# Hybrid decoder layer: the value product of four heads replaced by token sums of h

### What is the reference?

```python
h = rmsnorm(x, norm_pre_mix[l])                      # (1, 512, 1024)
xa, ga, q, fz, vi, og, gate_a, gate_b = jnp.split(h @ w_in[l], split_idx, axis=-1)   # each (.., 1024)
ya = rg_lru(causal_dwconv(xa, ...), ...) * gelu(ga)
# hgrn2(q, fz, vi, lb), per head of 128 channels:
f = lb + (1.0 - lb) * sigmoid(fz); log_f = log(f); k = (1.0 - lb) * sigmoid(-fz)
q_t = qc * exp(g_cum); k_t = kc * exp(-g_cum); k_dec = kc * exp(g_last - g_cum)
att = where(causal, q_t @ k_t.T, 0.0); o_intra = att @ vc
o = q_c @ s;  s = s * d_c[..., None] + kd_c.T @ v_c
ob = o_intra + o_inter
ob = ob * rsqrt(mean(ob * ob, -1) + EPS) * hg_norm_g[l]      # per head
yb = ob * silu(og)
mix = sigmoid(gate_a) * (ya @ w_branch_a[l]) + sigmoid(gate_b) * (yb @ w_branch_b[l])
x = x + rmsnorm(mix @ w_out[l], norm_post_mix[l])
# then rmsnorm, w_up (1024 x 5632), convolution, gelu gate, w_down (2816 x 1024), rmsnorm
```

### Which lines change?

The heads are split into DIRECT (0, 1, 2, 7) and JOINT (3 to 6). v0 now holds the direct heads; their outputs are made as before, with the own keys in the last 66 rows of the last token tile (k_last, a mask with base LAST) so that no v_own is needed. For the joint heads no v is made. Their scores (512 x 66 each) are kept in a_joint; after P7 the normalised window, kept as h_tok with tokens in the partitions, is multiplied by the scores of all four heads (264 columns), which gives h_sum (1024 x 264) in eight products over two banks, and each head's columns of h_sum then go through its 128 columns of v's weights in float32 (joint_outputs). ScalarE copies h_sum out of the banks. The v1 weights are loaded raw, after gBb, and are not split. The ring of raw slots has 8 slots; the slots R_V, R_H and R_H2 join it after v1b. The four joint heads' norm is made at once. The heads' order in og, v and w_branch_b is permuted on the host. The diff, cut to its core:

```diff
--- before.py
+++ after.py
...
-RING = 7
+RING = 8
 PARTS = 2
 
 
-SLOTS = [["gaa", "gab"], ["oga"], ["ogb"], ["v1"], ["gAa", "gAb"], ["gBa"], ["gBb"], []]
+SLOTS = [["gaa", "gab"], ["oga"], ["ogb"], ["gAa"], ["gAb"], ["gBa"], ["gBb"], ["v1"]]
+
+
+DIRECT = [0, 1, 2, 7]
+JOINT = [3, 4, 5, 6]
+HEAD_AT = DIRECT + JOINT
+JW = len(JOINT) * M
...
-SPLIT = [n for n, name in enumerate(TILES) if name[0] in "vP"]
+SPLIT = [n for n, name in enumerate(TILES) if name[0] == "P" or name[:2] == "v0"]
...
-        v_tm = new("v_tm", [P, HEADS, NT, P])
-        x_in = at("x_in", [P, NT, D], F32, off_v)
+        x_in = new("x_in", [P, NT, D])
+        h_tok = x_in
+        off_vt = top[0]
+        v_tm = new("v_tm", [P, KT, NT, P])
+        junk = at("junk", [P, D], F32, off_vt)
...
         a_pre = new("a_pre", [P, NT, M])
+        a_joint = new("a_joint", [P, NT, len(JOINT), M])
+        o_sq_joint = f_t[:, 0:JW]
+        h_sum = at("h_sum", [P, KD, len(JOINT), M], F32, off_h)
...
         o_p = bank[B_S][:, 2 * P:2 * P + M]
         o_sum = bank[B_R][:, 0:M]
+        h_acc = [bank[b][:, 0:JW] for b in (B_OWN, B_HALO)]
+        o_joint = bank[B_FZ][:, 0:JW]
+        o_sum_joint = bank[B_XA][:, 0:JW]
...
-                elif slot == R_V:
-                    sp.wait_ge(o_done, HEADS // 2)
+                elif slot in (R_V, R_H, R_H2):
+                    sp.wait_ge(tile_done, TILE["v1b"] + 1)
                 elif slot in (R_PART0, R_PART0_TOO):
                     sp.wait_ge(tile_done, TILE[f"P{HEADS - 2}"] + 1)
-                elif slot in (R_PART1, R_PART1_TOO, R_H, R_H2, R_H3, R_H4):
+                elif slot in (R_PART1, R_PART1_TOO, R_H3, R_H4):
                     sp.wait_ge(tile_done, LAST_P + 1)
...
                     pool.wait_ge(att_done, j)
-                    pool.wait_ge(o_done, j)
                 G.tensor_tensor(q_in[:, 0:MID], q_fm[:, j, 0:MID], rx[:, 0:MID], ALU.mult).then_inc(in_ready, 1)
                 G.tensor_tensor(q_in[:, MID:M], q_fm[:, j, MID:M], xx[:, MID:M], ALU.mult).then_inc(in_ready, 1)
-                G.tensor_tensor(k_in[:, 0:MID], k_t[:, PRE:PRE + MID], xx[:, 0:MID], ALU.mult).then_inc(in_ready, 1)
-                G.tensor_tensor(k_in[:, MID:M], k_t[:, PRE + MID:T], rx[:, MID:M], ALU.mult).then_inc(in_ready, 1)
+                G.tensor_tensor(k_last[:, LAST:LAST + MID], k_t[:, PRE:PRE + MID], xx[:, 0:MID], ALU.mult).then_inc(in_ready, 1)
+                G.tensor_tensor(k_last[:, LAST + MID:P], k_t[:, PRE + MID:T], rx[:, MID:M], ALU.mult).then_inc(in_ready, 1)
                 G.tensor_tensor(q_pre[:, :], q_fm[:, j, :], pq[:, :], ALU.mult).then_inc(in_ready, 1)
...
+                A(v_tm[:, :, t, :], bank[B_OWN + t % 2][:, :].rearrange("p (h c) -> p h c", c=P), ACT.Copy)\
-
-            def v_end(g):
-
-                act.wait_ge(own_read, READ[f"v{g}.{NT - 1}"])
-                act.dma_start(v_own[0:M, HALF * g:HALF * g + HALF].rearrange("p (h c) -> p h c", c=P),
-                              v_tm[LAST:P, KT * g:KT * g + KT, NT - 1, :]).then_inc(v_moved, 16)
...
+            def o_joint_out():
+                act.wait_ge(tile_done, TILE["v1b"] + 1)
+                A(o_f_joint, o_joint, ACT.Copy).then_inc(o_read, 1)
+                act.wait_ge(o_read, O_ALL)
+                A(o_sq_joint, o_f_joint, ACT.Square).then_inc(o_squared, 1)
+
+            def o_joint_log():
+                act.wait_ge(o_summed, O_ALL)
+                A(o_rs_joint, o_sum_joint, ACT.Ln, bias=col(eps_col, 0), scale=1.0 / P).then_inc(o_ln, 1)
+
+            def h_sum_copy(k):
+                act.wait_ge(h_sum_done, k + 1)
+                A(h_sum[:, k, :, :].rearrange("p a b -> p (a b)"), h_acc[k % 2], ACT.Copy).then_inc(h_sum_read, 1)
...
-                if j == 3:
-                    split_hi(TILE["v1b"])
-                if j:
+                if 0 < j < KT:
                     o_log(j - 1)
+                if j:
                     root(j - 1)
                 if j == 5:
-                    o_root(0)
+                    o_root(0, KT - 1, KT - 1)
+                if j == HEADS - 1:
+                    h_sum_copy(0)
...
+            h_sum_copy(1)
+            h_sum_copy(2)
+            h_sum_copy(3)
             gates(HEADS - 1)
+            h_sum_copy(4)
             nc.scalar.preload_act_table_set(SET_EXP)
             logs(HEADS - 1)
-            o_out(HEADS - 1)
+            h_sum_copy(5)
+            h_sum_copy(6)
             root(HEADS - 1)
-            o_log(HEADS - 1)
-            o_root(1)
+            h_sum_copy(7)
+            o_out(KT - 1)
+            o_log(KT - 1)
+            o_root(KT - 1, KT, KT)
+            o_joint_out()
+            o_joint_log()
+            o_root(KT, HEADS, O_ALL)
...
-                if t >= 2:
-                    dve.wait_ge(h_turned, 2 * t - 2)
                 for b in range(2):
                     c = slice(HALF * b, HALF * b + HALF)
                     if t == 0:
                         dve.wait_ge(g_spread, b + 1)
-                    V.scalar_tensor_tensor(out=h_tm[t % 2][:, c], in0=x_in[:, t, c], scalar=col(rs_c, t),
+                    V.scalar_tensor_tensor(out=h_tok[:, t, c], in0=x_in[:, t, c], scalar=col(rs_c, t),
...
-                if j:
-                    dve.wait_ge(o_done, j)
-                V.tensor_copy(a_pre[:, :, :].rearrange("p t m -> p (t m)"), pre_p).then_inc(pre_ready, 1)
+                if j in DIRECT:
+                    i = DIRECT.index(j)
+                    if i:
+                        dve.wait_ge(o_done, i)
+                    scores = a_pre
+                else:
+                    scores = a_joint[:, :, JOINT.index(j), :]
+                V.tensor_copy(scores[:, 0:NT - 1, :], pre_p[:, 0:M * (NT - 1)].rearrange("p (t m) -> p t m", m=M))\
+                    .then_inc(pre_ready, 1)
                 dve.wait_ge(consts_made, ALL_CONSTS)
-                V.copy_predicated(out=att[0:M, :], mask=amask[0:M, :].bitcast(U32), data=att_p).then_inc(att_ready, 1)
-
-            def yb_make(b):
-
-                four = slice(KT * b, KT * b + KT)
-                dve.wait_ge(o_exp, b + 1)
-                V.tensor_tensor(flat(o_f[:, four, :]), flat(o_f[:, four, :]), flat(o_rs[:, four, :]), ALU.mult)\
+                V.copy_predicated(out=scores[:, NT - 1, :], mask=amask[:, :].bitcast(U32), data=last_p).then_inc(att_ready, 1)
...
                 pe.wait_ge(kd_ready, j + 1)
                 pe.wait_ge(in_ready, 5 * j + 5)
                 if j:
-                    pe.wait_ge(o_read, j)
                     pe.wait_ge(pre_ready, j)
                     pe.wait_ge(att_ready, j)
-                for t in range(NT):
+                for t in range(NT - 1):
                     MM(pre_p[:, M * t:M * t + M], k_t[:, P * t:P * t + P], q_pre[:, :], start=True, stop=True)
-                MM(att_p, k_in[:, :], q_in[:, :], start=True, stop=True).then_inc(att_done, 1)
+                MM(last_p, k_last[:, :], q_in[:, :], start=True, stop=False, skip_group_check=True)
+                MM(last_p[0:LAST, :], k_t[:, PRE - LAST:PRE], q_pre[:, :], start=False, stop=True,
+                   skip_group_check=True).then_inc(att_done, 1)
 
             def outputs(j):
                 pe.wait_ge(att_ready, j + 1)
                 pe.wait_ge(pre_ready, j + 1)
-                pe.wait_ge(v_moved, 16 if j < HEADS // 2 else 32)
-                MM(o_p, v_own[0:M, P * j:P * j + P], att[0:M, :], start=True, stop=False)
+                i = DIRECT.index(j)
+                pe.wait_ge(own_read, READ["v0.3"])
+                if i:
+                    pe.wait_ge(o_read, i)
                 for t in range(NT):
-                    n = P if t < NT - 1 else LAST
-                    ins = MM(o_p, v_tm[0:n, j, t, :], a_pre[0:n, t, :], start=False, stop=t == NT - 1)
+                    ins = MM(o_p, v_tm[:, i, t, :], a_pre[:, t, :], start=t == 0, stop=t == NT - 1)
                 ins.then_inc(o_done, 1)
 
-            def summed(j):
-
-                pe.wait_ge(r_ready, j + 1)
-                pe.wait_ge(o_squared, j + 1)
+            def summed(i):
+
+                pe.wait_ge(r_ready, DIRECT[i] + 1)
+                pe.wait_ge(o_squared, i + 1)
                 MM(o_sum, ones[:, :], o_sq[:, :], start=True, stop=True).then_inc(o_summed, 1)
+
+            def h_summed(k):
+
+                if k >= 2:
+                    pe.wait_ge(h_sum_read, k - 1)
+                for t in range(NT):
+                    ins = MM(h_acc[k % 2], h_tok[:, t, P * k:P * k + P], a_joint[:, t, :, :].rearrange("p a m -> p (a m)"),
+                             start=t == 0, stop=t == NT - 1)
+                ins.then_inc(h_sum_done, 1)
+
+            def joint_outputs(tiles):
+
+                landed(tiles)
+                pe.wait_ge(sg_ready, HEADS)
+                pe.wait_ge(h_sum_read, KD)
+                for i in range(len(JOINT)):
+                    for k in range(KD):
+                        c = HALF * (k % KT) + P * i
```

(154 more changed lines are left out.)

28 lines of the change are left out of this document (8 added, 20 removed).

### Where does the old version spend its time?

The page is one execution under the profiler, slowest core; times in us unless marked ns, Lnnn a source line. Parts: engine busy times, 40 slices in busy tenths (PEclk is TensorE's granted clock), DMA queues, the critical chain, the costliest instruction groups (busy, mean ns, idle before and its releaser), DMA issues.

```text
span 362.5 us, 6894 instructions; the slowest of 8 cores (360.8 to 362.5 us)
## 1 busy us (share of the span) xinstructions
PE 353.0 (97%) x2869; PEld 215.9 (60%) x2869; DVE 178.4 (49%) x372; ACT 144.7 (40%) x248; POOL 43.3 (12%) x79
## 2 busy tenths in 40 slices
PE   6999999999999999999999999999999999999993
PEld 3778466486785888885685867754443544336330
DVE  2865805226777375146347485764431255433601
ACT  3654601156475641373454543744011432322301
POOL 1001004006050320014032050310000000000000
PEclk9999999999999999999999999999999999999999
DMA  7999879394635533055594709799999999999981
GB/s 207 321 341 370 273 230 312 114 313 134 233 116 183 166 111 122 0 138 165 181 306 155 237 21 320 246 290 317 279 322 349 328 348 331 338 349 334 338 297 33
DMA packets 14056, 86.72 MB, mean 239 GB/s; under 512 B 1719, under 2 KB 2759, under 8 KB 4040
## 3 DMA queue, kind: packets, MB, share of 16 engines
q1 hardware_dynamic: 13474, 86.00, 72.6%
q10 hardware_dynamic: 550, 0.27, 0.3%
HBM read 85.73 MB, written 0.26 MB: 237 GB/s over the span
## 4 chain that ended last, share of the span: by engine, by line
PE 83%; DMA 13%; ACT 1%; DVE 1%; SPq 1%; issue 0%; ACTq 0%
PE bank L1254 23%; DMA w_raw<-weights_dram 13%; PE bank L1264 12%; PE bank L1346 9%; PE bank L1350 8%; PE bank L1347 8%; PE bank L1243 4%; PE bank L1238 4%; PE bank L1239 4%; PE bank L1419 2%; PE bank L1409 2%; PE bank L1396 1%; PE bank L1398 1%; PE bank L1397 1%; PE bank L1358 1%; DVE w_lo L867 1%
## 5 line engine op out<-in xcount | busy, mean ns | idle before, releaser
L1346 PE MATMUL bank<-h_hi,w_hi 128*128 128x512 f32 x128 | 52.0, 407 | 0.0
L1347 PE MATMUL bank<-h_lo,w_hi 128*128 128x512 f32 x128 | 50.3, 393 | 0.0
L1254 PE MATMUL bank<-w_raw,g_f 128*32 128x512 f32 x320 | 36.3, 594 | 0.0
L1254 PE MATMUL bank<-w_raw,h_own 128*32 128x512 f32 x320 | 35.8, 594 | 0.0
L867 DVE TENSOR_TENSOR w_lo<-w_raw,w_hi 128x2048 fp32r<-128x2048 f32 x12 | 27.4, 2286 | 12.5 <-ACT w_hi L589 12.5
L1350 PE MATMUL bank<-h_hi,w_lo 128*128 128x512 f32 x128 | 32.4, 395 | 0.0
L562 POOL TENSOR_TENSOR k_t<-k_t,f_t 128x445 f32<-128x445 f32 x8 | 8.2, 1024 | 163.4 <-DVE f_t L977 163.4
L1346 PEld LDWEIGHTS bank<-h_hi,w_hi 128*128 128x128 f32 x128 | 24.1, 188 | 6.1 <-issue 0.4
L1350 PEld LDWEIGHTS bank<-h_hi,w_lo 128*128 128x128 f32 x128 | 24.1, 188 | 5.7
L1347 PEld LDWEIGHTS bank<-h_lo,w_hi 128*128 128x128 f32 x128 | 24.1, 188 | 4.9
L1238 PE MATMUL bank<-w_hi,h_hi 128*128 128x512 f32 x64 | 26.1, 408 | 0.3 <-ACT w_hi L589 0.3
(11 more groups left out here) (219 smaller groups left out, 547.9 us busy)
## 6 DMA issues: line engine op xcount, KB each, us to landing
w_raw<-weights_dram SPq DMA_DIRECT2D x77, 1024.0 KB, 15.3
x_in<-x_dram SPq DMA_DIRECT2D x4, 512.0 KB, 11.0
lru_w<-lru_w_dram SPq DMA_DIRECT2D x1, 1024.0 KB, 21.3
v_own<-v_tm ACTq DMA_DIRECT2D x2, 132.0 KB
valid<-there_dram SPq DMA_DIRECT2D x1, 256.0 KB, 21.3
x_own<-x_dram SPq DMA_DIRECT2D x2, 128.0 KB, 13.6
g_post<-gains_dram SPq DMA_DIRECT2D x2, 128.0 KB, 11.0
g_pref<-gains_dram SPq DMA_DIRECT2D x2, 128.0 KB, 9.3
```

What stands on the lines that cost most here:

```text
L1254: ins = MM(acc[Q * q:Q * q + Q, :], x[:, k0 + k, t:t + Q], w_raw[RAW_SLOT[tiles[q // 2]]][:, HALF * k:HALF * k + HALF], start=first and k ...
L1346: MM(psum, part_of(w_hi, k), h_hi[:, k, :], start=k == 0, stop=False)
L1347: MM(psum, part_of(w_hi, k), h_lo[:, k, :], start=False, stop=False)
```

### How long did it take before?

| What | Value |
|---|---|
| time, three runs | 364.02, 364.65, 385.54 us |
| profiled execution | 364.28 us |
| its span, slowest core | 362.5 us (cores: 360.8 to 362.5) |
| PE busy | 353.0 us (97%) |
| DVE, ACT, POOL busy | 178.4 (49%), 144.7 (40%), 43.3 us (12%) |
| chain that ended last | PE 83%, DMA 13% |
| HBM read | 85.73 MB, 237 GB/s over the span |
| granted TensorE clock, by core | 0.996 to 0.999 |

### What was predicted before the run?

TensorE was taken as the bound through the mixer, so its work and added waits count: 364.65 - 6.8 net work + 2.5 waits gives about 360.3 us, range 356.5 to 364.0 us.

### Did it help?

Run time went down by 1.6%.

The changed kernel takes 358.56 us (median; runs from 358.26 to 359.11 us). The kernel before beside it takes 364.31 us (364.02, 364.31 and 364.65 us); a run of 385.54 us has a die with a lowered clock, and such runs, which the median of 364.65 us above still counts, are left out of every comparison here. The ratio is 0.984, with a 95% interval of 0.9826 to 0.9854: 1.6% or 5.8 us faster.

The account below looks back on a forecast made before the run.

Parts of the forecast that it names:

- The second v product: v for the second four heads, on TensorE: eight steps like the one from 129.85 to 132.72 us, 22.4 us removed.
- the four heads' output products: Output products of four heads on TensorE: eight records 1.03 us, with the own-key product some 1.4 us; 5.5 us removed.
- The direct heads: Heads whose outputs are made as before: they lose the own-key product on TensorE, about 0.8 us removed.
- the scores to stay as they were: Score products of the heads on TensorE: taken as unchanged, with no term in the sum.
- Three square sums fewer: Three small square sums go from TensorE's work: 0.7 us removed.
- The token sums: Sums of h on TensorE: 32 products, 64 records of 264 columns at 0.222 us, 14.2 us added.
- The products through v's weights: 32 products of 66 columns on TensorE, 64 records at 0.13 us: 8.4 us added.
- Net work: TensorE's balance: 29.4 us removed against 22.6 us added, so minus 6.8 us.
- Waits of 2.5 us: TensorE waits: 2 us in the sums for ScalarE to empty two banks, 0.5 us for the joint heads' norm.
- The 0.5 us for the joint norm: TensorE's expected wait for the norm of the joint heads: 0.5 us added.
- the 0.8 us of waits for down weights: Down products' wait for the last weight train in the kernel before: 0.8 us, no term of the sum removes it.
- The weight stream: DMA of late weights: twelve late tiles in before the sums are through, against ten before P7 is done; moves forward with TensorE.

### Why was the prediction right, and which of its terms were off?

**The main cause.** The kernel is 5.8 us faster (5.9 us in the spans of the two profiles) because TensorE, which had no gap to give, has about 6.7 us less work, of which two waits took 1.6 us back, and because the slowest core's down products no longer wait for the last weights (1.2 us less in that stage; its first P product came 0.4 us later). From the first P product to the first down product it took 281.3 us instead of 286.4. On cores without a wait for weights, the way from the first P product to the end of the last down product took 301.0 us instead of 306.1 to 306.4. That such work counts one for one where the weights come forward with it was shown by taking 32 of the second v product's matmuls out of the kernel before: 6.2 us less on TensorE up to the za products, 6.3 us less in time. Where they do not, it can count for nothing, as the own keys show below.

**The second v product was to free 22.4 us, the four heads' output products 5.5 us.** Right. The v product took 22.5 us (129.85 to 153.24 us less 0.93 us for the scores within), and an output stage 1.30 us, so 5.2 us. The forecast named one step of 2.87 us as the pattern of eight, which would be 23.0 us; only the two steps behind a change of format take that, the others 2.79 us, and 22.4 us is 96 records at 0.233 us.

**The direct heads were to save 0.8 us, and the scores to stay as they were.** Mis-sized in both halves. An output stage of four full token tiles takes 0.81 us against 1.30, so 1.9 us for four heads. But the scores, whose last tile is now 128 columns of weights and another 62 on top, take 1.29 us against 1.04 in most heads, over all eight 10.2 us against 8.3: 1.9 us more that the sum had at nothing. With the own keys moved into the last token tile in the kernel before, for all eight heads, and no copy of v for them, TensorE was 1.9 us faster to the down products, and the time was the same (ratio 1.0003, 0.9989 to 1.0018).

**Three square sums fewer were to save 0.7 us.** Too much: the kernel before makes eight of them in 2.1 us, the changed one four and a fifth over 264 columns in 1.8 us, so 0.3 us.

**The token sums were to cost 14.2 us.** Right: 1.78 us each without the waits, 14.2 us.

**The products through v's weights were to cost 8.4 us.** Too dear: 64 records took 7.2 us, 0.112 us each. The 0.13 us came from eight records that included two of 62 rows, with a longer step at each change. What sets the 0.112 us is, by all that the trace shows, the load of 128 columns of weights per record: PEld (the weight load) was busy 7.07 of 7.10 us between 226.4 and 233.5 us, and 66 columns stream faster, as the first two records of head 7's outputs, right behind a wider product, start only 0.06 us apart (at 225.47 us). The Trainium skill, page "TensorE: Matmul & The Clock Gate", section "LDWEIGHTS (loading the stationary operand)", gives such a load as the number of its columns divided by 1.2, in ns, which makes an estimate of 107 ns for 128 columns. The trace agrees within 5% in the rate, 0.112 us from load to load; each load's own record is 0.19 us long and overlaps the next.

**Net work was to fall by 6.8 us.** It fell by about 6.7: 5.1 us less up to the down products, and another 1.6 us with the two waits removed. That the sum comes so close is in part luck: 1.1 us more was saved on the direct heads' outputs and 1.2 us less paid for the products through v's weights, which nearly cancels the 1.9 us of scores, the 0.4 us of square sums and the 0.3 us of the joint heads' outputs on the other side.

**Waits of 2.5 us were to be added.** Right in kind, too large by 0.9 us. ScalarE held the sums up twice, 0.51 us of idleness each, and with the slower restart each wait cost 0.78 us: 1.6 us in all, shown by the changed kernel with its sums over three banks instead of two, in which TensorE came to the za product 1.6 us sooner. The 0.5 us for the joint norm did not show: TensorE has no wait there, as za products lie between. Besides, the 0.8 us of waits for down weights in the slowest core went away, which the forecast had left in. These two terms are together about as large as the 1.7 us by which the forecast was too slow.

**The weight stream was to move forward with TensorE and not hold it back.** It held, narrowly. After P7 the queue ran at 319 GB/s and then stood nearly still (70 GB/s, a DMA share of 0.17) until the slots of v's joint weights were free. Twelve late tiles were in by then, as forecast, and ten in the kernel before at the end of P7. On the first chip no core of the changed kernel waited for down tiles, on another chip one core did, for 1.5 us. With seven raw slots instead of eight, one late tile fewer is in by then, the stream comes forward by some 3 to 4 us instead of 7.5 (estimates from the traffic left 250 us after the first P product: 16.8 and 16.5 MB against 15.4), and TensorE's 5.1 us are more than that. The kernel took 361.26 us instead of 358.4 (medians on one chip), and on another chip 363.31 us, 0.9922 of before, with 4.2 us of waits for down tiles on the slowest core.

**What stays open.** With the own keys alone TensorE gained 1.9 us and the time nothing, because the weights did not come earlier (17.9 MB left 250 us after the first P product, as before) and the mean wait for down tiles rose to 2.3 us. Why they did not is open, as the kernel before was not profiled on that chip. Of TensorE's 6.7 us the terms above account for 6.5. The smaller DMA scratch (dynamic_dma_scratch_size) that came with the change was in every variant of it, and its own effect was not run. And the share of the eighth slot is known only to about a microsecond or two, as the ratios with eight and seven slots (0.9801 to 0.9896, 0.9883 to 0.994) overlap.

### What carries over to other kernels?

Where a product over all tokens feeds only a narrow result, sum the inputs over the tokens first: here four heads with 264 score columns cost 21.5 us in float32 instead of 27.7 us for v in three fp32r products and its outputs. Price the new products from rows of the same width, and where few columns are streamed for each load of weights, as the 66 here, look at the weight load for the price. Where compute and a weight stream end together, count how many tiles lie ready when the new stage opens its slots, since one tile (2.9 us between the medians here) decides whether the slowest core sees the gain.

### What did the runs show that was not expected?

- A wait of TensorE costs more than the idle time shown: with 0.51 us of idleness the next record started 0.90 us after the last instead of 0.22, and the one behind it 0.33 us later, 0.78 us lost in all, though the granted clock stayed at 1.00. Records normally overlap, and the idle time is counted only from the end of the last one.
- A score stage that gained 62 columns of weights in two records and widened two others from 66 to 128 columns took 0.25 us longer, while the output stage, with two records fewer and no 62-row ones, took 0.50 us less. The kernel before's outputs show it: six records follow each other at 0.112 us, then the first of 62 rows comes after 0.205 us, the second after 0.162 and the next stage after 0.201. A mean by records hides this.
- Waits for the same weights differ widely between cores of one run: with seven slots 0.3 us on core 0 and 4.2 us on core 7. The time of the kernel is that of the worst of them, so one core's profile can understate what a lead of tiles is worth.
